# Reordering the input projection of a hybrid decoder layer: v before xl and gate, convolution on VectorE

## The chip, the cores and the metric

The kernel runs on one core of a Trainium2 chip. The metric is the device time in microseconds from launch to end. The engines are named as in the profile: PE is TensorE's matmul, PEld its weight load, DVE is VectorE, ACT is ScalarE, POOL is GpSimd, SP is SyncE.

## The reference, cut to what matters

One layer of a decoder for 512 prompt tokens and 8 x 4 sample tokens (544 columns in all), width 1024. One projection of the normed input gives eight parts; a recurrent group and a sparse attention group work on them, and both feed one output projection and a squared-ReLU MLP.

```python
xl, gate, q, k, v, qi, ki, wi = _split_proj(hn @ w_in)
q, k, qi, ki = rope of each
# recurrent group: 4-tap causal convolution, two block-diagonal gates, scan over time
xc = conv_b + xp[:, 0:T] * conv_w[0]
for j in range(1, CONV_W):
    xc = xc + xp[:, j:j + T] * conv_w[j]
r = sigmoid(xc @ w_a + b_a);  i = sigmoid(xc @ w_i + b_i)
log_a = -RG_C * softplus(-lam) * r
u = sqrt(-expm1(2 * log_a)) * (i * xc);  h_t = exp(log_a) * h_(t-1) + u_t
# attention group: each query keeps its best k keys by an indexer score, then softmax over them.
# sample queries look at 2048 cached keys in pages (cache_k, cache_v) and their own new ones
mix = concat(lru * gelu(gate), att) @ w_out
x = x + rmsnorm(mix);  x = x + rmsnorm(square(relu(rmsnorm(x) @ w_ff1)) @ w_ff2)
```

## The kernel before, in words

Each engine has its own program, written out by hand in order, and semaphores tie them. Activations lie transposed: channels on the partitions, the 544 tokens along the free dimension, in two halves of 272 columns (`hf`). A weight tile is 128 output channels of one part; a half product (`half_product`) is eight matmuls in F32 for one tile and one half, evacuated from one of four PSUM banks (`slot_free` makes product e wait for the evacuation of product e - 4). A `middle` callback puts another piece of work between its first four and last four matmuls.

PE's order before, from 120 us on: the k tiles with the first key steps between them; the four xl tiles with the next key steps; the four gate tiles, with the last key steps, the sample mask, the transposes of the sample probabilities and the first value steps between them; then the v tiles with value steps; then attention of the prompt. A key step (`key_scores`, L1347 to L1360, 32 of them) needs four pages of cached keys, 1 MB, which SP's queue streams through four slots; a value step (`value_products`, L1442 to L1458, 32 of them) is the same for cached values. Steps 20 to 31 of the values run inside prompt attention.

The recurrence of channel tile c goes round several engines: ACT makes four scaled copies of xl (`lru_taps`, L638 to L654), POOL adds them into `xc` (L487 to L489), PE makes four half products with the gate weights (`lru_gate`, L1362), ACT takes their sigmoids (`lru_gates`, L656), then an exponential, a square and a hyperbolic tangent (`lru_decay`, L663), POOL multiplies and adds (L496 to L505), ACT takes a root (`lru_root`, L672), POOL multiplies (L507, L508) and DVE scans over time (`scan`, L1024). All of it works in one set of buffers in `lx`, so tile c + 1 begins with the scan of tile c. DVE finds the best keys of prompt and sample (up to L1077), then masks the sample scores (L1080 to L1091), and in attention masks and normalizes each of 32 units (`masked` L1103, `normalized` L1113), while ACT takes the exponentials and evacuates the transposes (`exponentials` L786, `transposed_out` L792). A function of ACT that isn't in the table it holds is preceded by a table load; DMAs that ACT or POOL issue stand in their programs between the other instructions.

PE in attention, by unit u (two units, one pair of heads, for each `att_scores`), is this loop:

```python
            for u in range(ATT_UNITS + 5):
                if u < ATT_UNITS and u % 2 == 0:
                    att_scores(u // 2)
                if 2 <= u < ATT_UNITS + 2:
                    att_transposes(u - 2)
                if 4 <= u < ATT_UNITS + 3 and u % 2 == 0:
                    att_values(u // 2 - 2)
                if u % 3 == 1 and MID_VALUES + u // 3 < KSTEPS:
                    value_products(MID_VALUES + u // 3)
```

## Time and profile before

| what | value |
|---|---|
| median of 3 runs | 842.94 us (837.45 to 846.82) |
| the profiled execution's own time | 837.36 us |
| its span, first to last instruction | 835.5 us |
| PE busy | 795.5 us (95%) |
| DVE, ACT, POOL busy | 454.5, 442.4, 144.4 us (54%, 53%, 17%) |
| mean granted TensorE clock | 0.986 of full |

Times inside the profile count from the span's start. The changed part lies between 112 us (the loads of the tiles) and 325 us (the start of prompt attention). A few per cent of matmul records can be missing, so counts of them are rough; the spans on POOL are rough too.

### The profile page before, as it was taken

Reading aid. Unit: us, or ns where it says so; the run is one execution under the profiler, and the core shown is the slowest. Engines: PE = TensorE matmul, PEld = TensorE weight load, DVE = VectorE, ACT = ScalarE, POOL = GpSimd, SP = SyncE. Lnnn points to the kernel's source line nnn. Section 1 sums busy time; section 2 is a strip of 40 time slices with the busy share of each in tenths; the row PEclk is TensorE's granted clock in tenths of the full one; section 3 lists DMA queues with packets and bytes.
Section 4 is the critical chain, followed back from the end, with each engine's and each line's share of the span. In section 5 each row is a group of like instructions: output and inputs, shape, how many; then the busy total and the mean of one; then the engine's idle time right before and its main releaser. Section 6 shows DMA issues by size and latency. Waiting matters only on the chain.

```text
span 835.5 us, 16667 instructions
## 1 busy us (share of the span) xinstructions
PE 795.5 (95%) x6059; PEld 652.8 (78%) x6059; DVE 454.5 (54%) x890; ACT 442.4 (53%) x894; POOL 144.4 (17%) x153
## 2 busy tenths in 40 slices
PE   5998999999999999989989999999999999999993
PEld 4872677777664323458879999999999999999993
DVE  6208999998120016621568776544446755544444
ACT  3546654352777336632457787544436777643440
POOL 0787453322324260000000000000000100000000
PEclk9998999999999999999999999999999999999997
DMA  9455339999839989451114555555555655555541
GB/s 319 141 162 163 114 136 325 344 370 368 326 133 322 378 302 339 153 213 49 38 67 173 177 175 174 171 173 171 173 173 189 216 176 175 175 174 169 169 169 53
DMA packets 69789, 166.86 MB, mean 200 GB/s; under 512 B 8995, under 2 KB 14628, under 8 KB 69348
## 3 DMA queue, kind: packets, MB, share of 16 engines
q1 hardware_dynamic: 64484, 145.54, 51.1%
q10 hardware_dynamic: 3168, 12.68, 4.1%
q0 software_dynamic: 2080, 7.88, 2.7%
q8 instruction: 35, 0.57, 0.3%
q14 instruction: 22, 0.18, 0.1%
HBM read 161.40 MB, written 4.67 MB: 199 GB/s over the span
## 4 chain that ended last, share of the span: by engine, by line
PE 90%; ACT 4%; DVE 4%; issue 1%; DMA 0%; ACTq 0%; DVEq 0%
PE bank L1615 46%; PE bank L1258 25%; PE bank L1358 4%; PE bank L1511 4%; PE bank L1451 3%; PE bank L1538 1%; PE bank L1550 1%; PE bank L1563 1%; PE bank L1331 1%; DVE scp L998 1%; PE bank L1244 1%; PE bank L1372 1%; DMA regX<-in_xT 0%; PE bank L1313 0%; ACT L660 0%
## 5 line engine op out<-in xcount | busy, mean ns | idle before, releaser
L1140 DVE TENSOR_TENSOR w_lo<-w_raw,w_hi 128x1024 fp32r<-128x1024 f32 x128 | 156.8, 1225 | 119.6 <-ACT w_hi L842 118.9
L842 ACT CAST w_hi<-w_raw 128x1024 fp32r<-128x1024 f32 x128 | 133.9, 1048 | 88.9 <-DMA w_raw<-in_w_mlp 88.9
L1258 PE MATMUL bank<-regR,wring 128*128 128x272 f32 x640 | 160.5, 402 | 3.2 <-DVE regR L945 3.2
L1615 PE MATMUL bank<-hn_hi,w_hi 128*128 128x272 f32 x512 | 148.6, 290 | 2.9 <-issue 2.9
L1615 PE MATMUL bank<-hn_hi,w_lo 128*128 128x272 f32 x512 | 148.8, 291 | 0.0
L1615 PE MATMUL bank<-h_lo,w_hi 128*128 128x272 f32 x512 | 148.4, 290 | 0.0
L1615 PE MATMUL bank<-hn_lo,w_hi 128*128 128x272 f32 x512 | 147.8, 289 | 0.0
L1615 PE MATMUL bank<-h_hi,w_hi 128*128 128x272 f32 x512 | 147.8, 289 | 0.0
L1615 PE MATMUL bank<-h_hi,w_lo 128*128 128x272 f32 x512 | 147.6, 288 | 0.0
L1258 PEld LDWEIGHTS bank<-regR,wring 128*128 128x128 f32 x640 | 119.0, 191 | 35.8 <-issue 13.2
L1615 PEld LDWEIGHTS bank<-hn_hi,w_hi 128*128 128x128 f32 x512 | 97.0, 190 | 3.4 <-issue 3.3
L1615 PEld LDWEIGHTS bank<-hn_lo,w_hi 128*128 128x128 f32 x512 | 97.2, 190 | 0.1
L1615 PEld LDWEIGHTS bank<-hn_hi,w_lo 128*128 128x128 f32 x512 | 96.9, 189 | 0.0
L1615 PEld LDWEIGHTS bank<-h_hi,w_hi 128*128 128x128 f32 x512 | 96.5, 188 | 0.0
L1615 PEld LDWEIGHTS bank<-h_hi,w_lo 128*128 128x128 f32 x512 | 96.4, 188 | 0.0
L1615 PEld LDWEIGHTS bank<-h_lo,w_hi 128*128 128x128 f32 x512 | 96.2, 188 | 0.0
L1258 PE MATMUL bank<-regM,wring 128*128 128x272 f32 x256 | 59.3, 393 | 1.9 <-ACT regM L815 1.9
L1258 PEld LDWEIGHTS bank<-regM,wring 128*128 128x128 f32 x256 | 48.6, 190 | 12.1 <-ACT regM L815 2.2
L529 POOL DMA_DIRECT2D out<-regX x8 | 4.3, 543 | 291.4 <-DVE regX L1183 291.4
L868 ACT ACTIVATE lx<-bank 128x272 f32<-128x272 f32 x64 | 25.5, 399 | 48.7 <-PE bank L1615 48.7
L1177 DVE TENSOR_TENSOR h_lo<-lx,h_hi 128x272 fp32r<-128x272 f32 x64 | 28.3, 442 | 34.6 <-ACT h_hi L874 33.7
L1152 DVE TENSOR_TENSOR regQ<-regQ 128x272 f32<-128x272 f32 x42 | 18.4, 441 | 50.1 <-ACT regQ L824 30.8
(236 smaller groups left out, 1022.4 us busy)
## 6 DMA issues: line engine op xcount, KB each, us to landing
w_raw<-in_w_mlp SPq DMA_DIRECT2D x128, 512.0 KB, 3.5
arena<-in_ck SPq DMA_DIRECT2D x96, 256.0 KB, 4.4
arena<-in_cv SPq DMA_DIRECT2D x96, 256.0 KB, 4.3
regQ<-in_ck SPq DMA_DIRECT2D x32, 256.0 KB, 4.3
regX<-in_cv SPq DMA_DIRECT2D x32, 256.0 KB, 3.6
wring<-in_w_in ACTq DMA_DIRECT2D x12, 512.0 KB, 4.7
wring<-in_w_in SPq DMA_DIRECT2D x8, 512.0 KB, 7.6
wring<-in_w_out ACTq DMA_DIRECT2D x8, 512.0 KB, 5.4
```

The lines of the kernel that those rows point to most:

```text
L842: nc.scalar.copy(w_hi[n % 4][:, :], w_raw[n % 4][:, :]).then_inc(w_hi_rd, 1)
L868: nc.scalar.activation(relu_t[:, t % 2, :], bank[q % 4][:, 0:HALF], ACT.Relu).then_inc(mlp_ev, 1)
L998: ins = vec.scalar_tensor_tensor(out=acc, in0=sm[:, u % 2, 0:nk], scalar=w, in1=acc, op0=ALU.mult, op1=ALU.add)
L1140: vec.tensor_tensor(w_lo[n % 4][:, :], w_raw[n % 4][:, :], w_hi[n % 4][:, :].bitcast(F32), ALU.subtract).then_inc(w_lo_rd, 1)
L1152: ins = vec.tensor_tensor(sqT[:, total, c], sqT[:, total, c], sqT[:, order[k], c], ALU.add)
L1177: vec.tensor_tensor(h_lo[:, at], square_t[:, t % 2, :], h_hi[:, at].bitcast(F32), ALU.subtract).then_inc(h_lo_rd, 1)
L1244: ins = pe.matmul(bank[b][:, 0:HALF], averager[:, :], squares[:, k, c], start=(k == first), stop=(k == KT - 1))
L1258: ins = pe.matmul(bank[e % 4][0:parts, 0:HALF], lhs(k), rhs[:, k, hf * HALF:(hf + 1) * HALF], start=(k == 0), stop=(k == KT - 1))
L1358: ins = pe.matmul(bank[4 + s % 2][32 * b4:32 * b4 + 32, 0:P], qbd[:, 4 * (s // NPG) + b4, m, :], k_slot[slot][:, b4, m * P:(m + 1) * P], s ...
L1451: ins = pe.matmul(bank[4 + g][32 * b4:32 * b4 + 32, :], pT_rows[g][:, r, 32 * b4:32 * b4 + 32], v_slot[s % SLOTS][:, b4, :], start=(r == 0 ...
L1511: ins = pe.matmul(bank[e % 4][:, :], hnT[:, k, j * P:(j + 1) * P], w_value[:, k, :], start=(k == 0), stop=(k == KT - 1))
L1615: ins = pe.matmul(out, lhs[s][:, k * P:(k + 1) * P], rhs(k), start=(first and k == 0 and i == 0), stop=(last and k == KT - 1 and i == 2))
```

## The change

PE's order becomes: k tiles with key steps 0 to 12; v tiles with key steps 13 to 29 (`value_tile`, a key step after each two of its eight matmuls); xl tiles with the last two key steps, the scores of the new keys, all ten masks and the first five transposes; gate tiles with value steps 4 to 19 and the other transposes. The gates of the recurrence, two at a time, stand between halves of the last xl tile and of gate tiles 0, 2 and 3. The convolution is done wholly on DVE, in four steps that read and write `xc`, which has two buffers now (`xcs`). The buffers of attention (`probs`, `probsT`, `so`) move from `lx` to `regR`, since the recurrence of the last tile reaches into attention: its root is taken by ACT after exponential 2, and its scan stands on DVE at unit 4. POOL issues the stores of kT and kiT as soon as they are made. The weights' slots and the numbers of the products follow the new order; what is computed, and in which type, stays the same.

```diff
-TILE_SLOT = (0, 1, 0, 1, 0, 0, 1)
+TILE_SLOT = (0, 1, 0, 0, 0, 0, 1)
-E_QI, E_KW, E_Q, E_K, E_XL, E_GATE, E_V, E_WO, E_MIX = 0, 8, 10, 18, 26, 34, 42, 47, 63
+E_QI, E_KW, E_Q, E_K, E_V, E_XL, E_GATE, E_WO, E_MIX = 0, 8, 10, 18, 26, 31, 39, 47, 63
-        pT_bank = [bank[6 + n % 2] if n < 7 else bank[5] for n in range(10)]
+        pT_bank = [bank[6 + n % 2] if n < 5 else bank[5] for n in range(10)]
-        probs = [sm[:, 0, :], sm[:, 1, :], lx[:, 0:512], lx[:, 512:1024]]
+        probs = [sm[:, 0, :], sm[:, 1, :], regR[:, 0:512], regR[:, 512:1024]]
-        xc, gi, ga, dd, aa = (lx[:, i * NT:(i + 1) * NT] for i in range(5))
+        xcs = [lx[:, i * NT:(i + 1) * NT] for i in range(2)]
+        gi, ga, dd, aa = (lx[:, i * NT:(i + 1) * NT] for i in range(2, 6))
```

POOL:

```diff
             for m in range(CT):
                 rope(9 + m, kT[:, m, :])
+            eng.wait_ge(rope_out, 13)
+            eng.dma_start(kT_d, kT).then_inc(state_stored, 16)
             for c in range(CT):
-                eng.wait_ge(taps_rd, c + 1)
-                link(nc.gpsimd.tensor_tensor(xc, xc, gi, ALU.add))
-                link(nc.gpsimd.tensor_tensor(xc, xc, ga, ALU.add))
-                nc.gpsimd.tensor_tensor(xc, xc, dd, ALU.add).then_inc(xc_rd, 1)
+                eng.wait_ge(xc_rd, c + 1)
...
-                if c == 1:
-                    eng.wait_ge(rope_out, 13)
-                    eng.dma_start(kT_d, kT).then_inc(state_stored, 16)
-                    eng.dma_start(kiT_d, kiT[0:HD, :]).then_inc(state_stored, 16)
+            eng.wait_ge(gemm_ev, E_WO)
             for c in range(CT):
                 eng.wait_ge(scan_rd, c + 1)
```

ACT, the end of its order before attention (`lru_taps` is gone; before, `recurrence(11)`, the last root, stood before the last v tile's evacuation):

```diff
+            gate_out(0, 0)
+            sample_transposed(5)
+            lru_gates(1, 0)
+            lru_gates(1, 1)
+            gate_out(0, 1)
+            lru_gates(1, 2)
+            lru_gates(1, 3)
+            lru_decay(1)
+            sample_transposed(6)
+            sample_transposed(7)
...
+            gate_out(3, 0)
+            lru_gates(3, 0)
+            lru_gates(3, 1)
             gate_out(3, 1)
+            lru_gates(3, 2)
+            lru_gates(3, 3)
+            lru_decay(3)
+            load_tiles(eng, OUT0, range(CT))
             for u in range(ATT_UNITS + 2):
                 if u < ATT_UNITS:
                     exponentials(u)
                 if u >= 2:
                     transposed_out(u - 2)
+                if u == 2:
+                    lru_root(3)
```

DVE:

```diff
+            def convolution(c):
+                eng.wait_ge(gemm_ev, E_XL + 2 * c + 2)
+                out = xcs[c % 2]
...
+                    if j == 0:
+                        vec.tensor_scalar(out[:, 0:SEQ], prompt, w, bias, ALU.mult, ALU.add)
+                        last = vec.tensor_scalar(out_s, sample, w, bias, ALU.mult, ALU.add)
+                    else:
+                        vec.scalar_tensor_tensor(out=out[:, 0:SEQ], in0=prompt, scalar=w, in1=out[:, 0:SEQ], op0=ALU.mult, op1=ALU.add)
+                        last = vec.scalar_tensor_tensor(out=out_s, in0=sample, scalar=w, in1=out_s, op0=ALU.mult, op1=ALU.add)
+                    if j < 3:
+                        link(last)
...
+            sample_largest(1)
+            convolution(1)
+            scan(0)
+            convolution(2)
+            scan(1)
+            convolution(3)
+            scan(2)
             sample_out(0)
...
                     normalized(u - 1)
+                if u == 4:
+                    scan(3)
```

PE:

```diff
+                    if j < 4 and k % 2 == 1:
+                        if k == KT - 1:
+                            ins.then_inc(gemm_mm, 1)
+                        key_scores(10 + 4 * i + k // 2)
...
-                elif n == 7:
+                if n == 5:
                     eng.wait_ge(sm_ev, 10)
-                elif n >= 8:
+                elif n > 5:
                     eng.wait_ge(st_ev, n)
...
+            half_product(XL, E_XL, 0, 2, lambda: masks(6, 7))
+            two_transposes(0)
+            half_product(XL, E_XL, 1, 2, lambda: two_transposes(2))
+            masks(8, 9)
             sample_transposes(4)
+            two_gates(0, 0)
+            half_product(XL, E_XL, 0, 3, lambda: gates_and_value(0, 2, 0))
+            value_products(1)
+            half_product(XL, E_XL, 1, 3, lambda: value_products(2))
+            value_products(3)
+            half_product(GATE, E_GATE, 0, 0, lambda: value_products(4))
+            value_and_transposes(5, 5)
+            half_product(GATE, E_GATE, 1, 0, lambda: gates_and_value(1, 0, 6))
+            gates_and_value(1, 2, 7)
+            sample_transposes(6)
+            half_product(GATE, E_GATE, 0, 1, lambda: value_and_transposes(8, 7))
...
+            half_product(GATE, E_GATE, 0, 3, lambda: value_products(16))
+            value_products(17)
+            half_product(GATE, E_GATE, 1, 3, lambda: gates_and_value(3, 0, 18))
+            gates_and_value(3, 2, 19)
```

## Rows read from the trace of the kernel before

**Rows 1.** The page: the chain that ended last, by engine.

```profile
PE 90%; ACT 4%; DVE 4%; issue 1%; DMA 0%; ACTq 0%; DVEq 0%
```

**Rows 2.** Windows: length, PE, PEld, DVE, ACT, POOL busy, clock, DMA share, GB/s.

```profile
158.00:220.00 62.00, 61.58 (x776) 45.60 (x776) 46.57 (x102) 26.50 (x64) 19.90 (x20) 1.00 1.02 373
220.00:313.00 93.00, 89.58 (x525) 43.29 (x524) 12.00 (x29) 53.96 (x86) 34.92 (x45) 1.00 0.79 278
```

**Rows 3.** Waits of PE from 119 to 370 us: total us, times, longest us.

```profile
PE bank L1372 <- ACT lx L660: 2.0, 3, 1.0
...
PE bank L1437 <- ACT arena L704: 1.4, 1, 1.4
...
PE bank L1437 <- ACT regQ L704: 0.4, 1, 0.4
```

**Rows 4.** Timeline of the start of attention, ACT and PE.

```profile
313.17 0.49 PE L1538 MATMUL bank<-arena,regQ 64*128 64x128 f32 x4
...
314.18 0.40 ACT L789 ACTIVATE arena<-arena,stat 128x128 f32<-128x128 f32 x1
...
315.24 0.33 PE L1550 MATMUL bank<-ident,arena 128*128 128x128 f32 x1 [0.17 <-DVE arena L1117]
...
316.80 0.44 PE L1563 MATMUL bank<-arena 128*64 128x128 f32 x4
...
318.43 0.49 PE L1538 MATMUL bank<-arena,regQ 64*128 64x128 f32 x4
```

**Rows 5.** The chain in order of time: start us, us, what.

```profile
156.96 1.01 PE bank L1358 x32
...
184.82 1.83 PE bank L1258 x8
...
264.94 0.66 PE bank L1437 x4
...
270.76 1.00 PE bank L1451 x8
...
275.53 1.91 PE bank L1511 x4
```

**Rows 6.** Timeline of ACT at 220 us: start us, us, what.

```profile
220.15 0.40 ACT L741 ACTIVATE regM<-bank 128x272 f32<-128x272 f32 x1 [1.72 <-PE bank L1258]
...
221.09 1.28 ACT L660 ACT_TABLE_LOAD   x1
222.38 0.87 ACT L660 ACTIVATE lx<-bank,par 128x272 f32<-128x272 f32 x2
...
224.65 1.28 ACT L668 ACT_TABLE_LOAD   x1
...
227.29 0.73 ACT L670 ACTIVATE lx<-lx,sp 128x544 f32<-128x544 f32 x1
```

**Rows 7.** Timeline of the last recurrence, ACT, POOL and DVE.

```profile
295.55 1.57 POOL L498 TENSOR_SCALAR lx<-lx 128x544 f32<-128x544 f32 x1 [2.06 <-ACT lx L670]
...
303.73 0.66 ACT L674 ACTIVATE lx<-lx 128x544 f32<-128x544 f32 x1
...
304.53 1.34 POOL L507 TENSOR_TENSOR lx<-lx 128x544 f32<-128x544 f32 x1 [5.53 <-ACT lx L674]
...
306.19 2.41 DVE L1027 TENSOR_TENSOR_SCAN arena<-lx 128x544 f32<-128x544 f32 x1 [32.97 <-POOL lx L508]
```

**Rows 8.** Line L1075: count, duration in ns (min/median/max), starts.

```profile
L1075 DVE SCALAR_TENSOR_TENSOR arena<-regM,room,arena x1: 786/786/786, 203.6 to 203.6; 128x544 f32<-128x544 f32 x1
```

**Rows 9.** Timeline of DVE where the sample mask is made.

```profile
205.17 0.45 DVE L1077 TENSOR_SCALAR smask<-arena 128x544 fp32r<-128x544 f32 x1
```

**Rows 10.** DMA issues: KB each, median us from issue to landing.

```profile
out<-arena POOLq DMA_DIRECT2D x1, 1088.0 KB, 4.5
```

**Rows 11.** Windows around the start of the MLP, columns as in Rows 2.

```profile
427.73:432.23 4.50, 1.64 (x8) 1.04 (x7) 4.50 (x11) 2.52 (x7) 0.00 (x0) 1.00 0.32 110
...
432.94:436.35 3.41, 3.41 (x18) 3.41 (x17) 2.70 (x5) 0.00 (x0) 0.00 (x0) 0.50 0.00 0
```

More of the change, by code:

```diff
@@ L290, in build @@
         sp_rd = sem("sp_rd")
-        taps_rd = sem("taps_rd")
+        ki_stored = sem("ki_stored")
         xc_rd = sem("xc_rd")
@@ L1091, in _ @@
                 vec.tensor_scalar(sstat[:, g, 6:7], sstat[:, g, 5:6], -1.0, None, ALU.mult).then_inc(smax_rd, 1)
-            for c in range(1, CT):
-                scan(c)
             def sample_out(g):
```

297 lines of the change are left out of this document (135 added, 162 removed).

## The prediction

> **What bounds the kernel now.** I read the chain of waits by engine first: 90% of it is PE [rows 1]. So a change of order is worth what it takes from PE's idle time or adds to it, as long as PE's own work stays. Next the windows by stage: from 158 to 220 us PE does 61.58 of 62 us while the DMA engines are full at 373 GB/s; from 220 to 313 us it does 89.58 of 93 us, with ACT at 54 and DVE at 12 us [rows 2]. Then the list of PE's waits from 119 to 370 us, to see who ends them: three waits of gate products for the sigmoids before them, 2.0 us; two of sample transposes for the evacuation of earlier ones, 1.4 and 0.4 us [rows 3]. That is 3.8 us, all before attention begins at 313.17 us [rows 4]. It is all that the new order can win there. Attention itself starts with ACT ready: the first exponential follows the first scores by 1.0 us [rows 4].
>
> **The change, part by part. PE's own work.** Nothing is added. A piece between the halves of a product costs its own time and a little for the switch: a half product takes 1.83 us behind gates, a key step 1.01, a value step 1.00, four matmuls of a v tile 1.91 (they are two of its eight k) [rows 5]. The v tiles are cut into four pieces where they were cut into three, the first xl product is whole, the first v tile too. I count 46 groups of 32-column work between products before and 45 after: zero, with 0.2 us either way.
>
> **The five waits, -3.8 us.** Each had ACT just behind a table load or a long function when PE came. In the new order the gates of a tile stand a half product (1.83 us) and a value step apart, and the four taps are gone from ACT. A pair of sigmoids costs ACT a load of 1.28 and 0.87 us [rows 6], but the second pair of gates needs only the bank of the first, which is out 0.5 us into it, so half a product covers it. I take all five as gone.
>
> **New waits before attention, +1.5 us.** (a) Gate product 0 of tile 0 now waits for the fifth sample transpose to be evacuated, which stands directly ahead of it. That is the form of the 0.4 us wait [rows 3]: +0.4; behind it on PE are the rest of gates and product xl(0, 3). (b) Transposes 5 to 9 share one bank, so the eighth (number 7) waits for the evacuation of number 6, and ACT makes that after both sigmoids and the decay of tile 1. From the end of product gate(1, 0) ACT needs 0.1 + 0.40 (gelu), 1.28 + 0.87 (load and sigmoids), then 3.37 from the load at 224.65 to the tanh's end at 228.02, and some 0.6 for the copy: 6.6 us [rows 6]. PE does two gates (1.1), value 7 (1.0), transpose 6 (0.66), half a product (1.83) and value 8 (1.0): 5.6 us [rows 5]. So +1.0 or a little more; I take 1.1. Value 9 and everything behind waits with it. Bounds of the two: 0 to 3.
>
> **The recurrence round its engines.** Tile c + 1's sigmoids wait for scan c. The root of tile 0 stands behind product xl(1, 3), its gates for tile 1 come 9 to 10 us later on PE; what lies between is the root, a multiplication of 1.34, a small one and the scan, 3.6 us, or 4.7 with the slow scan of 2.41 [rows 7]. The same count gives some 10 us for tile 2 and 9 for tile 3, where the root needs 2.5 us more behind gate(1, 2). So these chains are covered, the last by about 2 us. On DVE the convolution is three operations of 0.79 us at most [rows 8], a shorter first one, four small ones and the links, 3 to 3.5 us a tile, in an engine with 12 of 93 us of work [rows 2]: zero. If that cover were gone it would be 3.5 us once, ahead of the first gates. POOL loses three additions a tile, which no wait of PE ended on: zero.
>
> **The masks.** They move up: by the work that now stands ahead of them PE asks for the first at about 218 us. The mask was ready at 205.6 us [rows 9], so nothing is late; the wait that the change adds to ACT for the prompt's mask is for work that precedes this one on DVE by the whole top-k search. Zero.
>
> **DMA, +0.5 us.** Over the v tiles a key step, 1.05 MB, comes each 1.91 + 1.01 = 2.92 us, 359 GB/s, under the 373 that the stage before had [rows 2, 5]. Xl's loads take the place that gate's had. But POOL's store of kT, 1088 KB, went out behind tile 1's recurrence, in the stage with 278 GB/s, and now goes out when the last k tile is rotated, into the full stream; at 373 GB/s that is 3.0 us of it [rows 2, 10]. Four slots give some cover. Bounds 0 and 3.0, and I take 0.5, since the stream runs ahead by slots. SP and POOL have nothing else behind it: POOL's next work is the copies behind convolution 0. The value steps come about 3 us apart, a rate the stream has shown; the loads of OUT0, now all at the start of attention, fall where PE will wait for ACT. Zero.
>
> **Attention's start, +8.1 us.** Here is what the order pays. Call T the end of gate(1, 3), PE's last product. PE then does two gates (1.1) and value 19 (1.0) and wants attention at T + 2.1. ACT has from T: gelu until T + 0.5, load and sigmoids until T + 2.7, the decay's load and three functions until T + 6.1 [rows 6], four DMA issues, of which I count 0.5 as not hidden (bounds 0 and 1.8), then exponential 0 at T + 6.6. Before, the first transpose came 1.06 after that exponential's start, and 2.07 after the first scores [rows 4]. Now it comes at T + 7.7, 5.6 after the scores: +3.5. Second, `lru_root(3)` stands behind exponential 2 and evacuation 0: ACT at T + 8.4, load 1.28, root 0.66, load 1.28 back to the exponential, exponential 3, evacuation 1, at T + 12.4 [rows 6, 7]. The input of the root is there at T + 9.2 (1.57 and 1.34 us on POOL behind the tanh [rows 7]), in time. PE's first `att_values` waits for evacuation 1: 4.7 behind the first transpose, where it was 1.56 [rows 4]: +3.1. Third, scan 3 on DVE at unit 4: POOL delivers at T + 12.1, the scan takes 1.29 or, with POOL reading beside it, 2.41, as the row shows [rows 7], and POOL does begin its next products just then. The mask of unit 5 comes at T + 15.1 and scores 3 at T + 15.5, 3.1 behind `att_values`, where it was 1.63 [rows 4]: +1.5. Nothing later gives this back: PE is busy for the rest of the stage and its end, and the value steps that could fill are in PE's order behind the waiting instructions.
>
> The Trainium skill speaks against the moved work here ("SBUF — State Buffer", section "Who interferes with whom"): DVE operations with two SBUF inputs and GpSimd's reads share ports, and the second blocks. By this rule the scan takes its slow value and masks may wait too; the trace agrees for the scan. The sum above already goes by the row.
>
> **The clock, +0.5 us.** Before the MLP, PE was busy 1.64 of 4.50 us, and then worked for 3.41 us at a granted 0.50 of its clock, 1.2 GHz instead of 2.4 [rows 11]. The two pauses in attention are of that size. Such a stretch costs at most half its length, 1.7 us, and here it falls on a PE that waits for ACT: 0 to 1.7 each, 0.5 taken.
>
> **The sum.** -3.8 + 1.5 + 0.5 + 8.1 + 0.5 = +6.8 us. Against the profiled execution's own 837.36 us that is 844.2; it lies 5.6 below the median of the runs shown, and on the median the forecast is 842.9 + 6.8 = 849.7 us. Not a large part of 843: within the 1% (8.4 us) that a measurement of this kernel can tell.
>
> **Rivals.** First, faster: attention hides ACT's tail. If DMA issues, loads and the root overlap better than I count, for instance because value steps and masks fill the pauses, only the first part is left: -3.8 + 1.5 = -2.3, with the new waits gone too -3.8, 839 to 841 us. It decides where ACT reaches exponential 0 before T + 3. For it: ACT's loads run ahead of its waits, as the load of 221.09 does, which ends before its data would be wanted [rows 6]. Against it: sigmoids, decay and root of tile 3 are one chain of 6.1 us behind PE's last gates. Chance 0.2, and 0.08 of it comes out over 1% faster by the scatter of the runs or gains I don't see.
>
> Second, slower by more: the pauses bring the clock down at a bad moment, or the key stream breaks. A fall of twice 3.41 us in value steps and scores adds 3.4 in place of 0.5, and the whole store of kT adds 3.0 in place of 0.5; one gives 852.5, both give 855 us. For it: the row at 432.94 [rows 11] and full DMA engines [rows 2]. Against it: PE is short of work, not of speed, in the pauses. Chance 0.25. The Trainium skill ("TensorE: Matmul & The Clock Gate", section "HAM oscillation — how this bites in real kernels") has it that idle stretches throttle the array and that the restart is paid each time; this trace agrees once, at 432.94 us.
>
> Third, ACT becomes the bound over the gate tiles: it has by the order of its functions 26 table loads for 19, 9 us more, against the sixteen taps that leave, and its order alternates gelu and sigmoids. If each of three tiles adds 1 us of waiting to PE, 853 us. Against it: it had 39 us to spare in 93 [rows 2]. Chance 0.07.
>
> **How the numbers follow.** The forecast has 0.48: its own range, from the bounds of its terms, is 846 to 854 us. Faster by over 1%: 0.08. Slower by over 1% (beyond 851.4): 0.2 of the second rival, 0.04 of the third and 0.08 of the forecast's upper end, 0.32. The rest, 0.60, is within 1%. The range from 840 to 856 us takes in the first rival's likelier half and the second's sum.
>
> **What the profile would show.** In PE's waits, L1372 behind L660 and the evacuation waits should be gone but for one of 1 us at transpose 7. T should lie about 2 us earlier than before's. At the start of attention, a pause of 3.5 us before the first transpose with ACT's tanh running, then one of 3 us with two table loads round a root, then one of over 1 us with the scan on DVE. A key step that waits for its slot in the first v tiles would show the store of kT. The prediction is wrong if PE goes from value 20 to the first transpose without a pause, or if pauses stand over the gate tiles.

## The result, and the profile after

The changed kernel took 851.49 us (median of 4 runs, 848.41 to 853.57), the kernel before 840.33 us in the same comparison (4 runs, 837.45 to 846.82). The ratio is 1.0126 [1.0092, 1.016], which on 840.33 us is 10.6 us more (7.7 to 13.4). The forecast was 6.8 us more. The traced executions are quick ones of their kernels: 848.41 us, the shortest of the four after, and 837.36 us, just under the shortest of the four before.

The profiled execution of the changed kernel has a span of 846.6 us, 11.1 us over the first trace of the kernel before. To see where these 11.1 us lie, I took seven starts of PE instructions that both orders have, and the time between them; the last row of the table is the end of the span. "First key step" is the first of `key_scores`, "scores(n)" is the n-th `att_scores` of attention, "transposes" and "values" are the first of `att_transposes` and `att_values`. Starts in us:

| PE instruction | before | after | stage up to it, before | after | added |
|---|---|---|---|---|---|
| first key step | 120.39 | 120.73 | | | 0.34 |
| scores(0) | 313.17 | 311.71 | 192.78 | 190.98 | -1.80 |
| first transposes | 315.24 | 317.69 | 2.07 | 5.98 | +3.91 |
| first values | 316.80 | 322.44 | 1.56 | 4.75 | +3.19 |
| scores(3) | 318.43 | 325.34 | 1.63 | 2.90 | +1.27 |
| output projection | 369.52 | 378.89 | 51.09 | 53.55 | +2.46 |
| MLP | 432.23 | 443.29 | 62.71 | 64.40 | +1.69 |
| end | 835.54 | 846.60 | 403.31 | 403.31 | 0 |

So the order wins 1.8 us until attention begins, and loses 10.8 us between the first scores and the projection, and 1.7 us in the projection. The chain of the changed kernel, from its page, has 2 points less of PE than before [rows 1]:

```profile
PE 88%; ACT 5%; DVE 4%; DMA 2%; issue 1%; SPq 0%; ACTq 0%; DVEq 0%
```

The windows of the changed kernel: length, busy time of PE, PEld, DVE, ACT, POOL, granted clock, DMA share, GB/s. First the second stage of [rows 2]; then the first key step to scores(0), on to scores(3), on to the projection, on to the MLP; last the stretch at half clock in attention.

```profile
220.00:313.00 93.00, 91.34 (x480) 54.72 (x478) 25.02 (x65) 57.20 (x82) 23.04 (x30) 1.00 0.73 249
...
120.73:311.71 190.98, 188.16 (x1813) 116.94 (x1813) 102.95 (x244) 84.25 (x164) 39.28 (x42) 1.00 0.86 307
311.71:325.34 13.63, 6.89 (x41) 2.49 (x37) 6.39 (x23) 10.53 (x24) 9.24 (x11) 0.72 0.93 335
325.34:378.89 53.55, 49.41 (x381) 23.36 (x380) 32.17 (x125) 30.91 (x99) 6.14 (x13) 0.94 0.57 185
378.89:443.29 64.40, 61.54 (x261) 50.52 (x261) 25.45 (x54) 23.20 (x54) 0.00 (x0) 0.97 0.22 82
...
317.68:331.33 13.65, 10.68 (x43) 3.79 (x43) 8.86 (x25) 7.19 (x21) 10.59 (x18) 0.50 0.82 304
```

In the 190.98 us before attention PE is idle for 2.82 us; in the old order's 192.78 us it was idle for 3.84 (its row stands with the second trace, below). In the 13.63 us from scores(0) to scores(3) it works for 6.89 us and ACT for 10.53: there ACT is the bound. The last row is what the kernel before has nowhere in attention: 13.65 us at a granted clock of 0.50, 1.2 GHz in place of 2.4, beginning where PE's longest pause ends.

PE's waits from 119 to 385 us, total us, times, longest us:

```profile
PE bank L1589 <- DVE arena L1152: 5.3, 3, 4.1
...
PE bank L1602 <- ACT arena L791: 1.7, 1, 1.7
PE bank L1483 <- ACT arena L671: 1.2, 1, 1.2
PE bank L1395 <- DMA regQ<-in_ck: 1.2, 1, 1.2
...
PE bank L1409 <- ACT kw_diag L673: 0.4, 1, 0.4
```

None of the five waits of [rows 3] is left. In their place stand 1.2 us at transpose 7 (L1483), 0.4 us at gate 0 of tile 0 (L1409) and 1.2 us of a key step for its pages (L1395). The start of attention in the timeline (start us, us, what; in brackets the idle time before it and what ended it):

```profile
313.12 0.49 PE L1577 MATMUL bank<-arena,regQ 64*128 64x128 f32 x4
313.82 0.75 ACT L651 ACTIVATE lx<-lx,sp 128x544 f32<-128x544 f32 x1
...
316.44 0.40 ACT L782 ACTIVATE arena<-arena,stat 128x128 f32<-128x128 f32 x1 [0.55 <-issue]
...
317.17 0.47 DVE L1152 TENSOR_SCALAR arena<-arena,stat 128x128 f32<-128x128 f32 x1
...
317.64 1.33 POOL L502 TENSOR_TENSOR lx<-lx 128x544 f32<-128x544 f32 x1
...
317.69 0.47 PE L1589 MATMUL bank<-ident,arena 128*128 128x128 f32 x1 [4.07 <-DVE arena L1152]
...
317.77 1.28 DVE L1152 TENSOR_SCALAR arena<-arena,stat 128x128 f32<-128x128 f32 x1
...
318.48 1.28 ACT L657 ACT_TABLE_LOAD   x1
...
319.37 0.29 DVE L1152 TENSOR_SCALAR regR<-regR,stat 128x128 f32<-128x128 f32 x1
...
319.78 0.66 ACT L657 ACTIVATE lx<-lx 128x544 f32<-128x544 f32 x1
...
320.45 1.28 ACT L782 ACT_TABLE_LOAD   x1
...
322.44 0.70 PE L1602 MATMUL bank<-arena 128*64 128x128 f32 x4 [1.73 <-ACT arena L791]
322.47 1.08 DVE L1152 TENSOR_SCALAR regR<-regR,stat 128x128 f32<-128x128 f32 x1
...
323.07 1.94 PE L1497 MATMUL bank<-arena 128*32 128x512 f32 x8
...
323.48 1.28 DVE L1023 TENSOR_TENSOR_SCAN arena<-lx 128x544 f32<-128x544 f32 x1
323.54 1.20 POOL L519 COPY pack<-arena 128x8 f32<-128x8 f32 x1
```

Read it from ACT. PE has its second scores done at 313.6 us; ACT begins the decay of tile 3 at 313.82 and reaches the first exponential (L782) at 316.44, so the first transpose waits 4.07 us. Then the root of tile 3 stands on ACT with a table load on each side (318.48 to 321.73), and the values wait for the evacuation (L791) behind it. The scan of tile 3 is on DVE when the mask of unit 5 is due, and takes its ordinary 1.28 us. It began 0.06 us before POOL's copy of 128x8, and here it is the copy that is slow: 1.20 us, where the same copy takes 0.19 us at 326.11. The value step (L1497) takes 1.94 us at half clock; it took 1.00 at full clock [rows 5]. And a normalization of DVE (L1152) beside a multiplication of POOL (L502) takes 1.28 us, another, with POOL as good as idle, 0.29.

### The profile page after: what moved, and what is told of

It reads as the page before. It is cut to its first block, busy times and chain, and to the rows that moved or that the text cites. A ratio compares the mean times of both kernels' runs of the same rounds, so it can differ in the third digit from the quotient of the medians.

```text
span 846.6 us, 16657 instructions
## 1 busy us (share of the span) xinstructions
PE 799.5 (94%) x6059; PEld 654.2 (77%) x6059; DVE 467.3 (55%) x922; ACT 434.7 (51%) x867; POOL 130.2 (15%) x141
## 3 DMA queue, kind: packets, MB, share of 16 engines
HBM read 161.40 MB, written 4.67 MB: 196 GB/s over the span
## 4 chain that ended last, share of the span: by engine, by line
PE 88%; ACT 5%; DVE 4%; DMA 2%; issue 1%; SPq 0%; ACTq 0%; DVEq 0%
PE bank L1654 46%; PE bank L1295 24%; PE bank L1395 3%; PE bank L1497 3%; PE bank L1430 3%; PE bank L1577 1%; DMA regQ<-in_ck 1%; PE bank L1589 1%; PE bank L1602 1%; PE bank L1368 1%; DVE scp L993 1%; PE bank L1281 1%; PE bank L1350 1%; ACT L643 1%; PE bank L1409 1%
## 5 line engine op out<-in xcount | busy, mean ns | idle before, releaser
L1295 PE MATMUL bank<-regR,wring 128*128 128x272 f32 x640 | 158.3, 399 | 4.4 <-DVE regR L940 4.4
```

The lines of the kernel that those rows point to most:

```text
L1295: ins = pe.matmul(bank[e % 4][0:parts, 0:HALF], lhs(k), rhs[:, k, hf * HALF:(hf + 1) * HALF], start=(k == 0), stop=(k == KT - 1))
```

## The experiments

Ten kernels, and the kernel before once more, each timed beside the kernel before on the same chip. Ratios are to the kernel before, with a 95% interval. They were timed in three sessions, in which the kernel before had medians of 839.93 (e1 to e4), 838.96 (e5 to e10) and 840.04 us (e11, e12, before_again). The stage lengths of their traces, in us, in the order of the table above (K: first key step to scores(0); A: to the first transposes; B: to the first values; C: to scores(3); D: to the output projection; E: to the MLP):

| kernel | K | A | B | C | D | E | ratio |
|---|---|---|---|---|---|---|---|
| before | 192.78 | 2.07 | 1.56 | 1.63 | 51.09 | 62.71 | |
| before_again | 193.66 | 2.08 | 1.56 | 1.62 | 51.11 | 64.39 | |
| after | 190.98 | 5.98 | 4.75 | 2.90 | 53.55 | 64.40 | 1.0126 [1.0092, 1.016] |
| e1_busy_pause | 190.61 | 5.98 | 4.69 | 2.57 | 53.89 | 64.39 | 1.0117 [1.0062, 1.0172] |
| e2_late_root | 191.61 | 5.98 | 2.96 | 2.79 | 55.18 | 65.69 | 1.0103 [1.0055, 1.0152] |
| e3_late_tail | 190.76 | 3.18 | 1.54 | 1.63 | 55.52 | 65.45 | 1.0067 [1.0044, 1.009] |
| e4_kT_store_back | 190.75 | 5.98 | 4.75 | 2.90 | 53.56 | 64.36 | 1.0085 [1.0051, 1.0118] |
| e5_transpose_6 | 190.38 | 5.98 | 4.81 | 2.89 | 53.57 | 64.40 | one run |
| e7_products_early | 191.82 | 3.18 | 1.58 | 2.90 | 52.73 | 65.48 | 1.0065 [1.0043, 1.0087] |
| e8_all | 189.19 | 1.93 | 1.70 | 1.63 | 52.54 | 64.37 | 0.999 [0.9978, 1.0003] |
| e10_pause_in_before | 192.77 | 6.53 | 2.15 | 2.90 | 53.12 | 64.40 | 1.0104 [1.0075, 1.0133] |
| e11_busier_pause | 191.10 | 5.98 | 4.67 | 2.56 | 52.36 | 64.40 | 1.0108 [1.0083, 1.0132] |
| e12_products_with_tiles | 189.20 | 1.92 | 1.71 | 1.63 | 51.93 | 64.37 | 0.9957 [0.9942, 0.9971] |

Two parts lie outside the table. The first key step comes between 120.4 and 123.1 us, and that differs also where no edit stands ahead of it (122.90 us in e8, 121.39 in e12). From the start of the MLP to the end it takes 403.3 us in some traces and 401.8 in others (e2, e3, e7, e11, e12), again with no edit there.

**The kernel before, a second time.** How much of the 11 us is chance of one trace?

> The kernel before, unchanged, profiled a second time. Its first trace has TensorE's clock at half for 3.4 us at 432.9 and for none of the attention, and 51.10 us from scores(3) to the output projection. If the stretches at half clock that the changed kernels show at 317 to 330 and at 369 to 380 us belong to the new order, this trace shows none there again and 51.1 us. If they come and go by chance, it may show one, and up to 2.5 us of the difference between the two kernels' traces would be no cost of the change.

840.92 us, span 839.1. Windows of the projection, then of its stretch at half clock, and one wait from PE's list; under them the window of stage K in the first trace of the kernel before, for PE's own work:

```profile
371.39:435.78 64.39, 61.54 (x260) 50.55 (x261) 25.46 (x54) 23.20 (x54) 0.00 (x0) 0.97 0.22 80
372.35:375.75 3.40, 3.40 (x9) 2.48 (x9) 0.00 (x0) 0.00 (x0) 0.00 (x0) 0.50 1.01 332
...
PE bank L1358 <- DMA arena<-in_ck: 0.8, 1, 0.8
```

```profile
120.39:313.17 192.78, 188.94 (x1813) 116.80 (x1813) 94.90 (x213) 98.12 (x199) 66.87 (x74) 1.00 0.89 314
```

Attention is as in the first trace, 51.11 us at a granted clock of 1.00. But here the projection begins with 3.40 us at half clock, and lasts 64.39 us as in the changed kernel. So the 1.7 us of stage E need not be a cost of the change. The fall in attention is one: both traces of the old order have none, and all that have ACT's tail there or a pause put in its place have one, except the one with the pauses filled (e11, below). And a key step of the old order can wait 0.8 us for its pages, too.

**A pause in the old order.** Is the pause itself to blame for what follows it?

```diff
+            for _ in range(12):
+                link(nc.scalar.copy(lx[:, 3072:3264], lx[:, 3072:3264]))
             for u in range(ATT_UNITS + 2):
```

> The kernel before, with twelve linked copies of 128x192 on ACT, without use, ahead of exponential 0 of attention: about 4.5 us of work where ACT was ready. It puts a pause of the changed kernel's first size into the old order and nothing else. Theory (a pause on PE at this place costs its length and then a stretch at half clock): first scores to first transpose 6 to 6.5 us in place of 2.08, the clock falls in attention, and the ratio is 1.007 to 1.009. Rival (value steps and units behind it take the pause up, or the clock stays): 1.003 to 1.005.

847.83 us, 4.63 us of pause put in. Windows from the first scores to scores(3), from there to the projection, and of the half clock; then the instruction that waited:

```profile
314.57:326.15 11.58, 6.82 (x41) 2.50 (x37) 3.42 (x22) 8.35 (x27) 0.62 (x1) 0.66 0.71 246
326.15:379.27 53.12, 49.34 (x381) 23.43 (x381) 30.22 (x124) 30.83 (x97) 1.85 (x3) 0.95 0.57 184
318.30:332.00 13.70, 10.77 (x47) 4.05 (x47) 4.86 (x31) 6.56 (x26) 0.00 (x0) 0.50 0.63 203
...
321.10 1.08 PE L1552 MATMUL bank<-ident,arena 128*128 128x128 f32 x2 [4.63 <-DVE arena L1119]
```

One pause of 4.63 us in the old order, with nothing else changed, brings some 13.7 us at half clock, and stages A to D take 6.53 + 2.15 + 2.90 + 53.12 = 64.70 us against 56.35: 8.35 us for a pause of 4.63. The pause is paid 1.8 times. The stretch begins inside the pause, 2.8 us before its end, and has the length that it has in the changed kernel. The ratio, 1.0104, is most of the change's own.

**Work for PE in the pauses.** Four useless matmuls before the first transpose, one later:

```diff
+                if u == 2:
+                    for _ in range(4):
+                        pe.matmul(bank[0][:, :], ident[:, :], kT[:, 0, 0:512], start=True, stop=True)
...
+                if u == 4:
+                    pe.matmul(bank[1][:, :], ident[:, :], kT[:, 0, 0:512], start=True, stop=True)
```

> Five matmuls of 128x512 F32 without use are added on PE where it only waits: four ahead of the first transpose of attention, one ahead of the first products with v. By the trace each takes 0.92 us, 3.7 of the 4.07 us pause and 0.9 of the 1.73 us pause. Theory of the clock (the pauses are what brought the 13.65 us at half clock, and these cost some 2.5 to 3 us): the clock stays at 1.00 through the start of attention, the pauses' ends stay where they are, and the ratio to the kernel before falls from 1.0126 to 1.009 or 1.010. Rival (the clock falls for another reason, or its fall cost nothing beside the waits for ACT and DVE): 1.0126 or more, since added work can only delay.

849.64 us. The long pause is filled, and the clock falls all the same, 7 us after the first transpose. Here are the 13.60 us that end 0.6 us before the fall, and the fall:

```profile
310.90:324.50 13.60, 10.68 (x57) 3.87 (x55) 5.45 (x20) 11.49 (x24) 7.82 (x10) 1.00 0.96 334
...
325.10:331.90 6.80, 5.67 (x23) 2.06 (x23) 4.47 (x15) 1.93 (x9) 5.13 (x11) 0.50 0.64 213
```

So a long pause is not needed for a fall: with pauses of 0.4, 1.1 and 1.4 us left, the clock still went. It went for half as long. One thing the trace gives besides: with the clock at 1.00 up to there, stage C is 2.57 us, 0.94 over the old order's, and PE waits in it for the mask that stands behind scan 3 on DVE. The second attempt fills more: four matmuls, then one, two and one.

```diff
+                fill = {2: 4, 3: 1, 5: 1}.get(u, 0)
+                for _ in range(fill):
+                    pe.matmul(bank[0 if u == 2 else 1][:, :], ident[:, :], kT[:, 0, 0:512], start=True, stop=True)
...
+                if u == 4:
+                    for _ in range(2):
+                        pe.matmul(bank[1][:, :], ident[:, :], kT[:, 0, 0:512], start=True, stop=True)
```

> The kernel after, with useless matmuls of TensorE (128x512, F32) in its attention: four ahead of the first transpose, one ahead of the second, two ahead of the first pass over the values and one in the slot behind it. The first attempt (four before the first transpose, one later) filled the 4.75-us pause and the clock still fell, at 325 us, so the time stayed. If the clock is lost because TensorE has too little work over the whole stretch from the first scores to the first values, and not because of one pause, filling all three pauses keeps the granted clock at 1.00 there: from scores(3) to the output projection 51.1 to 51.5 us as in the kernel before, in place of 53.56, and a ratio to the kernel before of 1.007 to 1.010. If it falls for another reason, or the fillers stand in the way of real work, the stretch keeps 53.5 or more and the ratio stays at 1.012 to 1.015.

848.42 us. Windows to scores(3) and from there to the projection, and two waits of PE behind scores(3):

```profile
312.63:325.84 13.21, 12.02 (x56) 4.54 (x52) 6.06 (x22) 10.08 (x23) 8.91 (x11) 1.00 0.95 340
325.84:378.20 52.36, 47.01 (x381) 22.68 (x380) 32.52 (x126) 31.20 (x99) 6.48 (x13) 1.00 0.56 189
...
327.02 0.33 PE L1589 MATMUL bank<-ident,arena 128*128 128x128 f32 x1 [0.68 <-DVE arena L1152]
...
328.38 0.33 PE L1589 MATMUL bank<-ident,arena 128*128 128x128 f32 x1 [0.66 <-DVE arena L1152]
```

In this trace the clock stays at 1.00 through attention, and so it divides the loss. From the first scores to the projection it takes 65.57 us, the changed kernel 67.18: the clock is worth 1.6 us, 0.4 before scores(3) and 1.2 behind. The other 9.2 us over the 56.35 of before stay with a full clock: 7.95 to scores(3), and 1.27 behind it. That last part is not 51.1 to 51.5 us, as was expected, but 52.36, and the two waits say why: they are for normalizations that DVE makes while POOL multiplies. By its ratio alone, 1.0108 [1.0083, 1.0132], this kernel can't be told from the changed one; the division rests on one pair of traces. Nor does the filling keep the clock each time: of the four executions, two took 846.37 and 846.82 us at mean granted clocks of 0.989 and 0.990, and two took 850.02 and 850.91 us at 0.982. By my estimate, from these means and a half clock of 0.50, the latter spent some 12 us more at half clock; where, no trace shows.

**The root behind attention.** `lru_root(3)` behind the loop on ACT, scan 3 behind `sample_out(1)` on DVE:

```diff
-                if u == 2:
-                    lru_root(3)
+            lru_root(3)
...
-                if u == 4:
-                    scan(3)
...
             sample_out(1)
+            scan(3)
```

> The root of tile 3 stands behind the last evacuation of attention on ACT and its scan behind the last sample output on DVE. Theory of ACT's tail: the wait of the first products with v (1.73 us, 4.75 us behind the first transpose) goes to under 0.5 us and scores 3 follow at once: 3.1 + 1.5 = 4.6 us less, of which up to 0.7 us comes back before the output projection, where PE then waits for the recurrence's product; with a shorter stretch at half clock it may be 6 us. Ratio 1.006 to 1.008. The first pause of 4.07 us stays as it is. Rival (the key stream and the clock, not the order on ACT): under 1 us, 1.012.

849.82 us. Stage B falls from 4.75 to 2.96 us, but D rises from 53.55 to 55.18. The first pause is the same as in the changed kernel, 4.08 us, but the half clock, which begins inside it, lasts only 6.8 us (318.8 to 325.6 us) in place of 13.65. So that first pause alone doesn't set the length of the stretch. Ahead of the projection PE now waits 6.01 us, behind POOL, which makes tile 3's multiplication and then all four products with gate in a row:

```profile
381.11 1.25 PE L1293 MATMUL bank<-regM,wring 128*128 128x272 f32 x2 [6.01 <-issue]
...
372.49 1.33 POOL L510 TENSOR_TENSOR lx<-lx 128x544 f32<-128x544 f32 x1 [50.57 <-ACT lx L657]
...
379.51 1.14 POOL L517 TENSOR_TENSOR regM<-regM,arena 128x544 f32<-128x544 f32 x1
```

The products of tiles 0 to 2 could have been made 50 us earlier; in POOL's order they stand behind its wait for root 3. That wait was at its place in the changed kernel, where the root came soon.

**The whole tail of ACT later.** As before, and the exponential, the square and the tangent of tile 3 spread over units 4, 6 and 8, the four DMA issues at unit 10:

```diff
-            lru_decay(3)
-            load_tiles(eng, OUT0, range(CT))
...
+                if u == 4:
+                    eng.wait_ge(lg_ev, 16)
+                    link(nc.scalar.activation(aa, ga, ACT.Exp, scale=sp[:, 3:4]))
+                elif u == 6:
+                    nc.scalar.activation(dd, aa, ACT.Square)
+                elif u == 8:
+                    nc.scalar.activation(ga, ga, ACT.Tanh, scale=sp[:, 3:4]).then_inc(tanh_rd, 1)
+                elif u == 10:
+                    load_tiles(eng, OUT0, range(CT))
```

> As the late root, and the exponential, square and tanh of tile 3 stand one by one behind exponentials 4, 6 and 8 of attention, the loads for the output projection behind 10. Theory of ACT's tail: exponential 0 starts 2.2 us of functions and some 0.5 us of issues earlier, so the pause of 4.07 us becomes 1.3 us or less, and with all pauses short the clock stays at 1.00: ratio 0.999 to 1.002, 9 to 11 us below the changed kernel. If the pause is short but the clock still falls for 13 us, 1.003 to 1.005. Rival (PE's start in attention is bound by DVE's masks and scans or by the value stream): not below 1.007.

845.8 us. The waits of PE (total us, times, longest):

```profile
PE bank L1300 <- issue: 6.0, 1, 6.0
PE bank L1594 <- DVE arena L1158: 1.7, 3, 1.3
```

Stages A to C take 6.35 us, where the changed kernel takes 13.63 and the old order 5.26. The pauses of attention's start are ACT's tail: decay and root of tile 3, and its loads. What is left of them, 1.27 us, is the gelu and the sigmoids that PE's last gates release. The 6.0 us ahead of the projection stand again, and so only 5 of the 10.6 us came back. That trace also shows the clock at half for 10.2 us from 368.5 us, around that wait.

**The same with the products early.** POOL makes the products of tiles 0 to 2 before it waits for root 3:

```diff
+                if c == 3:
+                    eng.wait_ge(gemm_ev, E_WO)
+                    for done in range(3):
+                        product_and_state(done)
                 eng.wait_ge(root_rd, c + 1)
```

> As the late tail, and POOL makes the products and state copies of tiles 0 to 2 before it waits for the root of tile 3, instead of behind it. In the run of the late tail PE waited 6.01 us ahead of the output projection, where it was 1.93 us before, because four products and their copies, some 1.5 us each, came one after the other once the late root was there, and the clock fell there for 10.2 us. Theory (that order on POOL gave back what the late root had won): three of the four products leave the chain, 4.1 us less waiting, down to 1.9 to 2.5, and the stretch at half clock there is gone or 3.4 us: 4 to 7 us less than the late tail, ratio 0.999 to 1.002. Rival (the root, POOL's multiplication and the scan of tile 3 alone are too long for that place): the wait stays over 4 us, ratio 1.005.

843.48 us. The waits of PE:

```profile
PE bank L1304 <- ACT regM L820: 2.2, 1, 2.2
...
PE bank L1404 <- DMA regQ<-in_ck: 1.7, 1, 1.7
PE bank L1598 <- DVE regR L1162: 1.3, 3, 0.8
```

The wait ahead of the projection is 2.2 us, near the 1.9 of the old order, and D falls to 52.73. The ratio, 1.0065, stands where e3's stood: in this trace the key step's wait is 0.6 us longer, stage C is 1.3 longer, at half clock from 317.0 us, and a new wait of 0.8 us has come at a normalization. The 3.8 us of the wait were gained, and most of them lost elsewhere. The half clock around the projection's start, too, is shorter (6.8 us in place of 10.2) but not gone. The expected 0.999 to 1.002 was missed, and the rival was not what held it up: the wait went as the theory said. The fall at 317.0 us came behind a longest pause of 1.27 us.

**The store of kT back at its old place.**

```diff
-            eng.wait_ge(rope_out, 13)
-            eng.dma_start(kT_d, kT).then_inc(state_stored, 16)
...
+                if c == 1:
+                    eng.wait_ge(rope_out, 13)
+                    eng.dma_start(kT_d, kT).then_inc(state_stored, 16)
```

> POOL stores kT behind tile 1's recurrence again; nothing else is changed. Theory: the wait of 1.16 us of a key step for its slot goes, the key steps 17 to 30 land at least 2 us ahead of their use instead of just in time, and the time falls by 1.2 us, up to 2.5 where other executions waited longer: ratio 1.010 to 1.011. Rival (the stream is too slow for v tiles with a key step each 2.92 us whatever else is loaded): the wait stays or moves to a later step, no change.

848.69 us. The wait of 1.16 us of key step 17 is gone, and one of 0.9 us has come, at key step 30:

```profile
PE bank L1395 <- DMA arena<-in_ck: 0.9, 1, 0.9
```

Stage K is 0.23 us shorter. That is no measure of the store's worth: seven traces have the store early and the same key steps, and all wait at key step 17, for 0.9 to 1.7 us; three of them wait again at step 30, for 0.2 or 0.3. So the stream of key pages is what is short, and the store decides where it shows: a wait at step 17 for one of 0.9 at step 30. At its old place in the order the store still took 8.2 us to land. The ratio, 1.0085 [1.0051, 1.0118], overlaps that of the changed kernel.

**Transpose 6 evacuated before the decay of tile 1.**

```diff
-            lru_decay(1)
             sample_transposed(6)
+            lru_decay(1)
```

> The changed kernel with the evacuation of transpose 6 ahead of tile 1's decay on ACT. Theory of the prediction's step (b): the wait of 1.22 us ahead of transpose 7 goes, and key step 0 to the first scores takes 189.8 us in place of 191.0. Rival (root of tile 1, now 0.6 us later, or another evacuation makes PE wait instead): 190.5 or more.

848.57 us in one run. The 1.2 us at transpose 7 are gone from PE's waits, but that of the key step is longer, 1.5 in place of 1.2 us:

```profile
PE bank L1395 <- DMA regQ<-in_ck: 1.5, 1, 1.5
```

Stage K gains 0.6 us of the 0.9 that the two leave. The key steps stand ahead of the edit, so their wait is chance of the trace. With all waits for key pages taken off, stage K is 189.7 to 189.9 us in the changed kernel, e1, e2, e3, e4, e7 and e11, and 188.6 us here: the edit is worth 1.1 to 1.3 us, the whole wait.

**All repairs at once.** e7, e4 and e5 together; key step 30 inside the first xl product; and the last gates, all four, between the halves of the last gate product, with their sigmoids before its gelu:

```diff
-            half_product(XL, E_XL, 0, 0)
+            half_product(XL, E_XL, 0, 0, lambda: key_scores(30))
...
-            half_product(GATE, E_GATE, 1, 3, lambda: gates_and_value(3, 0, 18))
-            gates_and_value(3, 2, 19)
+            def gates_value_gates():
+                gates_and_value(3, 0, 18)
+                two_gates(3, 2)
+
+            half_product(GATE, E_GATE, 1, 3, gates_value_gates)
+            value_products(19)
```

> As the early products, and four more edits: the gates of tile 3 stand both between the halves of the last gate product, and their sigmoids ahead of its gelu; the evacuation of transpose 6 stands ahead of tile 1's decay; kT's store is back behind tile 1's recurrence; key step 30 stands between the halves of the first xl product. Theory: each removes a wait seen in the trace, 1.2 us at transpose 7, 1.2 or 0.9 us at a key step, 1.2 us at the first transpose of attention, so key step 0 to the first scores takes 188.6 us in place of 191.0 (192.8 before), the first scores to the first transpose under 2.5 us, and the ratio is 0.993 to 0.998: the order as such is worth 3 to 4 us. Rival (the waits only move to the next place that is as tight): 1.000 or more.

838.94 us, 0.999 [0.9978, 1.0003]: the loss is gone, but there is no gain, and the expected 0.993 to 0.998 was missed, by a little at its upper end. Stages A to C take 5.26 us as in the old order, K is 3.6 us shorter, D 1.45 longer. In D, DVE and POOL at 326 us:

```profile
326.11 1.34 POOL L490 TENSOR_TENSOR regM<-regM,arena 128x544 f32<-128x544 f32 x1
...
326.19 1.42 DVE L1162 TENSOR_SCALAR regR<-regR,stat 128x256 f32<-128x256 f32 x1
...
327.66 0.44 PE L1601 MATMUL bank<-ident,regR 128*128 128x128 f32 x2 [0.85 <-DVE regR L1162]
...
331.31 0.35 DVE L1162 TENSOR_SCALAR regR<-regR,stat 128x256 f32<-128x256 f32 x1
```

The normalization of 128x256 takes 1.42 us when POOL's multiplication began 0.08 us before it, and 0.35 us when POOL is idle.

**The products with their tiles.** e8, and product c - 1 as soon as gate's tile c - 1 is out:

```diff
+                if c > 0:
+                    eng.wait_ge(gemm_ev, E_GATE + 2 * c)
+                    product_and_state(c - 1)
...
-                if c == 3:
-                    eng.wait_ge(gemm_ev, E_WO)
-                    for done in range(3):
-                        product_and_state(done)
...
+            eng.wait_ge(gemm_ev, E_WO)
             product_and_state(3)
```

> The kernel with all repairs at once, which stood at 0.999 [0.998, 1.000] of the kernel before, and GpSimd's product and state copies of tile c-1 issued as soon as that tile's gate is evacuated, in place of three in a row beside the attention's first normalizations. If those products beside VectorE's normalizations cost the 0.85-us wait at 330 us and the 2.2 us ahead of the output projection, both go: from scores(3) to the output projection some 51.5 us in place of 52.54, and the ratio is 0.996 to 0.998. If they delay the tail of the convolution (the recurrences of tiles 0 to 2 queue behind them on GpSimd) or take VectorE's port beside the scans instead, the gain is given back ahead of the attention and the ratio stays at 0.999 or rises to 1.001.

836.67 us, 0.9957 [0.9942, 0.9971], which beats both kernels: 3.4 us below its own runs of the kernel before (840.04). Its chain, and its windows by stage:

```profile
PE 91%; DVE 5%; ACT 2%; issue 1%; DMA 0%; ACTq 0%; DVEq 0%
...
121.39:310.59 189.20, 188.30 (x1813) 116.72 (x1813) 102.59 (x238) 84.30 (x165) 44.89 (x52) 1.00 0.88 311
310.59:315.85 5.26, 4.80 (x41) 1.97 (x37) 3.51 (x22) 4.36 (x16) 0.00 (x0) 1.00 0.80 253
315.85:367.78 51.93, 47.09 (x381) 22.70 (x381) 32.48 (x125) 33.80 (x103) 6.19 (x9) 1.00 0.67 242
```

Before attention PE is idle for 0.90 us. The 0.85-us wait is gone and D is 0.6 us shorter than in e8. The wait ahead of the projection stayed, 2.25 us. The ratio fell by more than 0.6 us would give. The traces of e8 and e12 differ by 3.6 us: besides the 0.6, by 1.5 us ahead of the first key step and by 1.5 us behind the start of the MLP, where e8's trace has 3.4 us at half clock and e12's has none. No edit stands at either place. The two ratios also come from different sessions, with medians of the kernel before 1.1 us apart. So how much of the step from 0.999 to 0.9957 belongs to the products is open; that e12 is faster than the kernel before is not, since its slowest run (837.11 us) is below the fastest of the kernel before beside it (837.43).

## Why the prediction was off, step by step

Its direction and its mechanism were right: a small gain before attention, and a larger loss at attention's start from ACT's tail. Its size was 6.8 us where the ratio says 10.6 (7.7 to 13.4). The likeliest class of the forecast was a result within 1% (chance 0.60); the ratio, 1.0126, fell in the one with 0.32. The forecast time of 849.7 us lies only 1.8 us under the measured 851.49, and that is in part luck: it was added to a median of 842.94 us, and beside the changed kernel the old one took 840.33.

**PE's own work: zero predicted, -0.8 measured.** Before attention PE is busy for 188.16 us, in the old order's stage K (120.39 to 313.17 us) for 188.94. The bound of 0.2 us was too tight. The second trace of the old order has 189.01 us, so this is no chance of one trace. By line, the half products take 0.8 us less and the gates 0.6 less, the v tiles 0.8 more; these sums overlap, and no run shows the reason.

**The five waits: right.** All are gone, 3.8 us.

**New waits: right.** +1.5 predicted; 0.4 at gate 0 of tile 0 and 1.2 at transpose 7 stand where they were put, for the reasons given. e5 shows the second: it leaves with one line moved, and takes 1.1 to 1.3 us with it.

**DMA: +0.5 predicted, 1.2 measured,** within the bounds, and for another reason than the store of kT alone: e4 moves the wait from key step 17 to key step 30, 0.9 us there. Over the traces with the same key steps these waits come to 0.9 to 1.9 us, so 1.2 is one draw of them. The store took 8.6 us to land in place of 4.5 [rows 10]. A stream at 359 GB/s against 373 was called covered; from 158 to 208 us all transfers together ran at 385 to 402 GB/s, and the key stream still came short once.

These four are -0.8 - 3.8 + 1.6 + 1.2 = -1.8 us; the prediction's were -3.8 + 1.5 + 0.5 = -1.8. The sum was right because two misses, of 0.8 and of 0.7 us, cancelled.

**Attention's start: right in its sum, the third term partly by luck.** Predicted +3.5, +3.1 and +1.5, measured +3.9, +3.2 and +1.3, together 8.4 for 8.1. e3 shows the cause of the first two: with decay and root moved, 7.3 of these 8.4 us go, and e8, with the last gates' sigmoids earlier, takes off the rest. The third term was put down to a scan of 2.41 us; it took 1.28, but it began 1.3 us after POOL's delivery (322.19 us), behind a normalization that took 1.08 us in place of 0.29. So scores(3) came 15.5 us behind PE's last product, as forecast, with the scan's price wrong. e1 shows what was there: at full clock the stage is 0.94 us longer, with a wait of 0.9 us for the mask behind a scan of ordinary length; the rest is half clock.

**The clock: the term that was mis-sized.** "PE is short of work, not of speed, in the pauses" led to +0.5 with bounds of 0 to 1.7 for each of two falls of 3.41 us. But the fall is 13.65 us long, and most of it lies behind the pauses, on PE's ordinary work. In attention it is worth 1.6 us by e11 (0.4 of it inside the 8.4 us above), and 1.7 us more in the trace fell on the projection, which the second trace of the old order has too. The row of 3.41 us at the start of the MLP [rows 11] was the nearest, behind one pause of 2.86 us; here three pauses, of 4.07, 0.95 and 1.73 us, came within 10 us. But e10 has 13.70 us behind a single one of 4.63, which costs 8.35 in all, and e2 has 6.8 us behind one of 4.08. What sets the length is open.

**"Nothing later gives this back", and nothing later was charged.** This is the second miss: +1.27 us behind scores(3) with a full clock. Moving the tail of the recurrence into attention also put POOL's products beside DVE's normalizations. The prediction named the shared port, but charged it to the scan alone. The normalizations were the ones that paid: 1.28, 1.08 and 1.07 us for one that takes 0.29 us alone. The scan did not: it was issued first, and POOL's copy took 1.20 us in place of 0.19. In the old order a multiplication of POOL (L517) began at 306.11 us, 0.08 before the scan, and the scan took 2.41 [rows 7]. The Trainium skill ("SBUF — State Buffer", section "Who interferes with whom") says so too: `tensor_scalar` can enter a mode that uses the port pair that is shared with GpSimd, and the order of issue decides who blocks. The traces agree: in the pair at 317.64 us in the changed kernel and the pair at 326.11 us in e8 POOL began first, by 0.13 and 0.08 us, and DVE took over 1.2 us. That most of the 1.27 us belongs to these normalizations is read from e11's two waits, 0.68 and 0.66 us; no run takes them alone out of the changed kernel.

**The account.** By e11's division, attention costs 7.95 us at its start with a full clock (8.1 predicted), 1.6 for the clock (0.5 predicted) and 1.27 for the normalizations (0 predicted): 10.8 in place of 8.6, so 2.2 us are missing in the forecast. With it 6.8 becomes 9.0. The first pair of traces shows 10.7 from the first key step on, 1.7 of it the projection's clock; against the second trace of the old order it is 8.1, since that one has the projection's half clock too and a longer stage K. The ratio's 10.6 (7.7 to 13.4) holds both.

**The rivals.** The first, that attention hides ACT's tail, is refuted by the pause of 4.07 us. The third, ACT as the bound over the gate tiles, too: PE is busy 91.34 of 93 us there, more than before [rows 2]. The second, a slower clock and the broken key stream, was half right: the clock cost more, the key stream 1.2 us and not 3.0, and the result, 851.49 us, lies just under its 852.5. That convolution, masks and recurrences stay covered is read from PE's waits, where none of them stands but behind the last tile; no run tried them apart.

## What to carry to other kernels

When a chain of one engine (here ACT's decay and root of the last tile) is moved across the border of a stage, price not only the pause of the engine that waits but the slower clock behind it, and what each freed or delayed engine then does beside the next stage: a 4.63-us pause cost 8.35 us. Look for work that stands in another engine's order behind the moved wait (POOL's three products) and pull it ahead; that repair, the right place for the tail and a few smaller moves turned 1.0126 into 0.9957. And when predicted and measured sums agree, check the terms: here two misses of 0.8 and 0.7 us cancelled.

## What the runs showed of the hardware that was not expected

- With the four-matmul filler PE was busy 10.68 of 13.60 us, and 0.6 us later the granted clock fell to 0.50, for 6.8 us, with no pause longer than 1.4 us in those 13.60; in e11's trace, with 12.02 of 13.21 us, it did not fall there. In e7 it fell for 3.4 us behind a longest pause of 1.27 us. So no pause of 4 us is needed.
- Behind pauses of 4.07 and 4.63 us the half clock lasted 13.65 and 13.70 us, with one of 4.08 us (e2) 6.8; at the projection it lasted 3.40 behind a wait of 1.9 us, and some 10.2 around one of 6.0 (e3).
- The same program can have 3.40 us at half clock at the projection in one run and not in another: 64.39 and 62.71 us for the same work.
- A DVE normalization (TENSOR_SCALAR, 128x256) beside a POOL TENSOR_TENSOR took 1.42 us in place of 0.35. When the DVE instruction is issued first, POOL's is the one that is slow: a COPY of 128x8 took 1.20 us in place of 0.19.
